# Down weights of the last eight chunks through a bf16 copy in DRAM, and other loads of the crossing in a new order

## The chip, the cores and the metric

The kernel runs on all 8 cores of one Trainium2 chip. Each core computes two of the sixteen sequences; nothing is exchanged. The time is the device time of the slowest core, in microseconds (us). PE is TensorE's matmul side, DVE VectorE, ACT ScalarE, POOL GpSimd, SP SyncE. DMAs are issued by POOL (the software queue, q0) and by SP (the hardware queue, q1); a load that changes f32 to bf16 on the way is issued by POOL.

## The reference

One encoder layer over (16, 2048, 1024), in f32:

```
a = rmsnorm(h);  q, k, v, zu, zv = split(a @ w_in)             # 512, 128, 128, 512, 512 columns
attn = windowed_gqa(q, k, v, sink)                              # blocks of 128, +-128 window, ALiBi
sgu  = gelu(zu) * (mix_128x128(layernorm(gelu(zv))) + b)        # per 128-token chunk
h = h + concat(rmsnorm(attn), rmsnorm(sgu)) @ w_out
c = rmsnorm(h);  gate, val = split(c @ w_up)                    # 2816 columns each
gate = conv over positions, width 3, centred, + bias            # needs one token to each side
h = h + (gelu(gate) * val) @ w_down                             # 2816 x 1024
h = h + (p @ w_ple_proj) * sigmoid(rmsnorm(h) @ w_ple_gate)
out = rmsnorm(h) * g_final
```

## The kernel before

A core has 4096 tokens: 32 blocks of 128, or 16 pairs (windows) of 256. The work is in two halves. The *mixing* half goes over the blocks (projections, attention, gating, output projection) and stores h to DRAM (`hmid`). The *MLP* half goes over the 16 windows w. A window has 22 chunks of 128 of the 2816 hidden columns: `U(w, ci)` is the two up projections of chunk ci (16 matmuls, gate and value), with taps and gelu on ACT and DVE, giving `uT`. Then `DN(n, half)` for each of the window's two blocks n runs 22 matmuls of 512 columns against the down weights `dn`, and `G` and `P3` do the embedding gate for the window before. The stretch where the halves meet is the crossing; window 0's first ten U chunks already stand in the end of the mixing half.

Each engine has its own written order of jobs. `FIRST` and `LAST` are the begin and the end of the mixing half, `STEADY` is one interval over a pair i = 0 to 14 in the middle, put together by `mixing`; `feeding` makes the order of the MLP half for all engines. An engine does its jobs strictly in this order, and stands still at each semaphore that is not there yet. SP's and POOL's jobs are mostly DMA issues. A DMA queue works through its packets in order.

Names that matter here:
- `up[gi, part]`: up weights in six groups of chunks (`UPG`, the last of three chunks, 19 to 21), loaded as bf16 by `LOAD_UP` on POOL; `SCALE_UP` multiplies each of 8 slices by a gain, 80 in all for the groups 0 to 4; `SCALE_UP5` does group 5 on DVE in window 0. Group 1's place in SBUF is not used by anything in the first half; group 0's place holds the first x blocks.
- `dn_a` (chunks 0 to 4) and `dn_b` (5 to 21): down weights, loaded by `LOAD_DN` on POOL in three parts, 1 (chunks 5 to 13), 0 (0 to 4), 2 (14 to 21), with a semaphore each, `dn_in[k]`. They overlap tiles of the mixing half, so they can't be loaded before its end. DN waits for part 0 first, then 1 at chunk 5 and 2 at chunk 14.
- `LOAD_A n` (SP) loads hA, block n of h; `NORM_A n` squares it on ACT (line 749) and scales it on POOL into `cb`; `TURN n` (SP, line 1197) transposes cb by DMA into `cT`, the input of U, and on DVE (lines 929, 931) copies one column at the border of two windows, the halo. `U(w, 0)` waits for the halo that comes with TURN of block 2w + 2. TURN 4 and TURN 5 overwrite window 0's cT, so they wait for its last U.
- `LOAD_R n` (SP) loads hR, the block to which DN's result is added. `LOAD_GFIN` (SP) loads the final gain, used first by FINAL of block 0. `LOAD_WG` (POOL) loads the gate weights wg and wp, `LOAD_PT` the transposed embedding; `SCALE_WG` on DVE uses wg from window 1's chunk 6 on.
- `LOAD_XT i` (POOL) loads the transposed x of pair i, two intervals ahead of `KV i`.

In the list of the mixing half a `LOAD_UP` place takes the next load from interval 4 on, and a `SCALE_UP` place takes a scaling if the loads are far enough ahead:

```
if i >= 4 and scales and 80 - len(scales) < 72 - 8 * len(fill):
    jobs.append(("SCALE_UP", *scales.pop(0)))
```

What is left goes to the end of the list, ahead of `LAST`: eight scalings, those of group 4, part 1.

Of the kernel before, what the change touches and what calls it, by code (L numbers as in the profile page):

```python
# [20 lines left out]
F32, BF16 = dt.float32, dt.bfloat16  # L21
# [15 lines left out]
RMS_EPS = 1e-6  # L37
LN_EPS = 1e-5
DNA = 5
LH = 16  # L40


STEADY = {
# [4 lines left out]
    "DVE": [("KV", 0), ("MIX", -2), ("LN_B", -1), ("MASK", -1, 0), ("MASK", -1, 1), ("Q", 0, 1), ("MIX", -1), ("MASK", -1, 2), ("OUT", -3),  # L48
            ("MASK", 0, 0), ("PV", -1), ("MASK", 0, 1), ("MASK", 0, 2), ("LN_A", 0), ("LN_B", 0), ("RB", 1), ("PV", 0), ("OUT", -2), ("LN_A", 1)],
    "POOL": [("LOAD_UP",), ("NORM_SGU", -2), ("SCALE_UP",), ("STATS", 1), ("SCALE_UP",), ("SCALE_UP",), ("NORM_SGU", -1), ("SCALE_UP",),  # L50
            ("SCALE_UP",), ("NORM_ATT", -1), ("SCALE_UP",), ("LN_A", 0), ("LOAD_XT", 2), ("SCALE_UP",), ("NORM_ATT", 0), ("LN_A", 1), ("SCALE_UP",)],
    "SP": [("STORE_H", -4), ("T", -2), ("LOAD_X", 4), ("STORE_H", -3), ("T", -1), ("LOAD_X", 5)],
}
FIRST = {
# [20 lines left out]
            ("LN_B", 4), ("MIX", 4), ("LN_A", 5), ("LN_B", 5), ("OUT", 2), ("LN_A", 6), ("MIX", 5), ("OUT", 3), ("LN_A", 7), ("LN_B", 6), ("OUT", 4),  # L75
            ("LN_B", 7)],
    "POOL": [("XT", 0), ("XT", 1), ("LOAD_WZ",), ("STATS0",), ("XT", 2), ("XT", 3), ("STATS1",), ("DIAG", 1), ("STATS", 2), ("XT", 4), ("XT", 5),
            ("NORM_ATT", 0), ("NORM_ATT", 1), ("STATS", 3), ("NORM_ATT", 2), ("XT", 6), ("XT", 7), ("NORM_ATT", 3), ("LN_A", 0), ("NORM_ATT", 4),
            ("LOAD_XT", 4), ("LN_A", 1), ("NORM_SGU", 0), ("LN_A", 2), ("NORM_SGU", 1), ("NORM_ATT", 5), ("NORM_ATT", 6), ("LN_A", 3),
            ("NORM_SGU", 2), ("LN_A", 4), ("NORM_SGU", 3), ("LN_A", 5), ("NORM_SGU", 4), ("NORM_SGU", 5), ("LN_A", 6), ("STATS", 4), ("LN_A", 7),  # L80
            ("LOAD_XT", 5)],
    "SP": [("SETUP_BIAS",), ("T", 0), ("T", 1), ("STORE_H", 0), ("T", 2), ("LOAD_X", 8), ("STORE_H", 1), ("T", 3), ("LOAD_X", 9), ("T", 4),
            ("STORE_H", 2), ("STORE_H", 3), ("T", 5), ("LOAD_X", 10), ("LOAD_X", 11), ("STORE_H", 4), ("LOAD_X", 12)],
}
# [15 lines left out]
            ("U_END", 0, 6), ("U", 0, 8), ("U_END", 0, 7), ("U_END", 0, 8), ("U", 0, 9)],  # L100
    "POOL": [("NORM_SGU", 28), ("NORM_SGU", 29), ("NORM_ATT", 29), ("NORM_A", 0), ("LN_A", 30), ("NORM_ATT", 30), ("NORM_A", 1), ("LN_A", 31),
            ("NORM_A", 2), ("NORM_SGU", 30), ("NORM_A", 3), ("NORM_SGU", 31), ("LOAD_UP", 5, 0), ("NORM_ATT", 31), ("LOAD_UP", 5, 1), ("LOAD_DN", 1),
            ("LOAD_DN", 0), ("LOAD_DN", 2)],
    "SP": [("LOAD_A", 0), ("T", 28), ("STORE_H", 26), ("STORE_H", 27), ("LOAD_A", 1), ("T", 29), ("LOAD_A", 2), ("TURN", 0), ("LOAD_A", 3),
            ("STORE_H", 28), ("TURN", 1), ("TURN", 2), ("TURN", 3), ("STORE_H", 29), ("STORE_H", 30), ("LOAD_A", 4), ("STORE_H", 31), ("LOAD_A", 5),
            ("LOAD_GFIN",)],
}
OF_PAIRS = ("KV", "RB", "Q", "STATS", "LOAD_XT")
BY_DMA = NBLK - 2
# [13 lines left out]
def mixing(engine):  # L123

    jobs = [("SETUP",)]
    own = set(FIRST[engine]) | set(LAST[engine]) | {("LOAD_X", n) for n in range(8)} | {(a, i) for a in ("STATS", "LOAD_XT") for i in range(4)}
    jobs += FIRST[engine]
    fill = [(gi, part) for gi in range(5) for part in range(2)]
    scales = [(gi, part, k) for gi in range(5) for part in range(2) for k in range(8)]
    for i in range(NPAIR - 1):  # L130
        for j in STEADY[engine]:
            if j[0] == "LOAD_UP":
                if i >= 4 and fill:
                    jobs.append(("LOAD_UP", *fill.pop(0)))
            elif j[0] == "SCALE_UP":
                if i >= 4 and scales and 80 - len(scales) < 72 - 8 * len(fill):
                    jobs.append(("SCALE_UP", *scales.pop(0)))
            else:
                at = j[1] + (i if j[0] in OF_PAIRS else 2 * i)
                if not (0 <= at < (NPAIR if j[0] in OF_PAIRS else NBLK)) or (j[0], at, *j[2:]) in own:  # L140
                    continue
                if j[0] in ("SC", "MASK") and j[2] not in keys_of(at):
                    continue
                jobs.append((j[0], at, *j[2:]))
    if engine == "POOL":
        while scales:
            jobs.append(("SCALE_UP", *scales.pop(0)))
    return jobs + LAST[engine]


def feeding(begun):

    jobs, due, count = [], [], [0]

    def later(k, *job):
        due.append((count[0] + k, job))

    def put(*job):
        jobs.append(job)
        name, n = job[0], job[1] if len(job) > 1 else None  # L160
        if name == "P3":
            later(1, "SQ_OUT", n)
            later(3, "FINAL", n)

    def flush():
        while any(k <= count[0] for k, _ in due):
            ready = [d for d in due if d[0] <= count[0]]
            for d in ready:
                due.remove(d)
                put(*d[1])  # L170

    def job(*j):
        flush()
        put(*j)
        count[0] += 1

    for w in range(NW):
        for ci in range(begun if w == 0 else 0, NFC):
            if ci == (10 if w == 0 else 4):
                put("LOAD_R", 2 * w)  # L180
                put("LOAD_R", 2 * w + 1)
                put("LOAD_PT", w)
            if ci == 3 and w >= 1:
                put("NORM_P", 2 * w - 2)
            if ci in (0, 1) and w > 0 and w + 2 < NW:
                put("LOAD_A", 2 * (w + 2) + ci)
            if ci in ((6, 12) if w > 0 else (14, 18)) and w + 2 < NW:
                put("NORM_A", 2 * (w + 2) + (ci in (12, 18)))
            if w == 0 and ci == 16:
                put("LOAD_WG")  # L190
            job("U", w, ci)
            if ci > 0:
                put("U_END", w, ci - 1)
            if ci == NFC - 1:
                put("U_END", w, ci)
            if w == 0 and 11 <= ci < 19:
                put("SCALE_UP5", ci - 11)
            if w == 1 and 6 <= ci < 14:
                put("SCALE_WG", ci - 6)
        u = 2 * w - 2  # L200
        if w == NW - 1:
            todo = [("TD", u), ("DN", u + 2, 0), ("DN", u + 2, 1), ("G", u, 0), ("G", u, 1), ("P3", u), ("TD", u + 1), ("DN", u + 3, 0),
                    ("DN", u + 3, 1), ("TD", u + 2), ("G", u + 1, 0), ("G", u + 1, 1), ("P3", u + 1), ("G", u + 2, 0), ("TD", u + 3),
                    ("G", u + 2, 1), ("P3", u + 2), ("G", u + 3, 0), ("G", u + 3, 1), ("P3", u + 3)]
        else:
            todo = [("TD", u), ("DN", u + 2, 0), ("TURN", u + 6), ("DN", u + 2, 1), ("G", u, 0), ("G", u, 1), ("P3", u), ("TD", u + 1),
                    ("DN", u + 3, 0), ("TURN", u + 7), ("DN", u + 3, 1), ("G", u + 1, 0), ("G", u + 1, 1), ("P3", u + 1)]
            todo = [j for j in todo if (w >= 1 or j[0] in ("DN", "TURN")) and j[1] < NBLK]
        for j in todo:

            if j[0] == "G" and j != ("G", NBLK - 2, 0):
                flush()
                put(*j)
                continue
            job(*j)
            if j[0] == "TD" and j[1] % 2 == 0 and j[1] < NBLK - 2:
                put("NORM_P", j[1] + 1)
            if j == ("TD", NBLK - 3):
                later(2, "NORM_P", NBLK - 2)
# [32 lines left out]
def build_nc():  # L252
# [192 lines left out]
    with ExitStack() as st:  # L445
# [16 lines left out]
        wq_in = [sem(f"wq_in{k}") for k in range(2)]  # L462
        wz_in = [sem(f"wz_in{k}") for k in range(2)]
        wout_in = [sem(f"wout_in{k}") for k in range(2)]
        up_in = {g: sem(f"up_in{g[0]}{g[1]}") for g in up}
        dn_in = [sem(f"dn_in{k}") for k in range(3)]
        wg_in, wp_in, ident_in, wsT_in, ind_in, gvec_in, dtab_in, sink_in, bsf_in, lng_in, lnb_in, convp_in, gfin_in, bslo_in = [
# [34 lines left out]
        def tensor_program(pe):  # L502
# [9 lines left out]
            for job in jobs["PE"]:  # L512
# [119 lines left out]
                elif name == "U":  # L632
# [6 lines left out]
                        c_ready(q, 2 * w + 1)  # L639
                        q.wait_ge(halo_done, halo[2 * w + 1] if w % WPS == WPS - 1 else halo[2 * w + 2])  # L640
                    if gi < 5:
                        q.wait_ge(up_scaled, 16 * gi + 16)
                    else:
                        q.wait_ge(up5_scaled, 16)
                    take(b, (tap_right, c + 1))
# [335 lines left out]
        def gpsimd_program(pool):  # L981
# [55 lines left out]
            for job in jobs["POOL"]:  # L1037
# [44 lines left out]
                        q.wait_ge(sgs_done, NBLK)  # L1082
                    pool.dma_start(up[gi, part], wup_d[gi, part].rearrange("k p n -> p k n")).then_inc(up_in[gi, part], 16)
                elif name == "LOAD_DN":
                    c0, c1 = ((0, DNA), (DNA, 14), (14, NFC))[job[1]]
                    q.wait_ge(*((out_made, NBLK) if job[1] == 2 else (uvz_made, NBLK)))
                    for b in range(4):
                        c_ready(q, b)
                    pool.dma_start(dn_a if job[1] == 0 else dn_b[:, c0 - DNA:c1 - DNA, :], wdn_d[c0:c1].rearrange("k p n -> p k n")).then_inc(dn_in[job[1]], 16)
                elif name == "SCALE_UP":  # L1090
                    gi, part, k = job[1:]
                    q.wait_ge(up_in[gi, part], 16)
# [46 lines left out]
        def sync_program(sp):  # L1139
# [7 lines left out]
            for job in jobs["SP"]:  # L1147
                name = job[0]
                if name == "SETUP":
# [7 lines left out]
                    sp.dma_start(lng_bc, lng_d.partition_broadcast(128)).then_inc(lng_in, 16)  # L1157
                    sp.dma_start(lnb_bc, lnb_d.partition_broadcast(128)).then_inc(lnb_in, 16)
                    sp.dma_start(convp, convp_d.rearrange("p (c f) -> p c f", f=4)).then_inc(convp_in, 16)
                elif name == "LOAD_X":  # L1160
                    load_x(job[1])
                elif name == "T" and job[1] < BY_DMA:
# [132 lines left out]
```

## Time and profile before

| | us |
|---|---|
| median of 3 runs | 1562.93 |
| lowest, highest | 1562.28, 1695.72 |
| the profiled execution, time | 1569.41 |
| its span, from the first to the last instruction, core 0 | 1567.2 |
| spans of the eight cores | 1551.3 to 1567.2 |

The profile is of one execution. Its engines' busy time is 1469.6 us on PE, 903.1 on DVE, 710.8 on ACT and 446.2 on POOL. In lines of the order of time the first number is the start, the second the duration, both in us from the span's start, and the brackets hold the idle time ahead and what ended it.

### The profile page before, as it was taken

To read this page: it belongs to the slowest core of one execution; us is meant where nothing else is said; L and a number is where in the kernel's file an instruction comes from. 1 tells how busy PE (TensorE), PEld (TensorE's weight loads), DVE (VectorE), ACT (ScalarE), POOL (GpSimd) and SP (SyncE) were. 2 spreads that over 40 slices of the span, in tenths; PEclk is the share of its full clock that TensorE was granted. 3 is DMA by queue.
4 is the path that set the end of the run, shared out by engine and by line. 5 is a ranking of instruction groups with operands and counts; after the bars stand their busy time and mean duration, and the time that the engine had idled before them with its cause. 6 is when DMAs were issued, how large, how long until landed. Compare 5 with 4: busy or idle time off the path is not lost.

```text
span 1566.9 us, 32642 instructions; the slowest of 8 cores (1551.3 to 1567.2 us)
## 1 busy us (share of the span) xinstructions
PE 1469.6 (94%) x10817; PEld 979.1 (62%) x10920; DVE 903.1 (58%) x1740; ACT 710.8 (45%) x1303; POOL 446.2 (28%) x814
## 2 busy tenths in 40 slices
PE   4899999999894699999999999999999999999996
PEld 3545555555473376675867768576675867758572
DVE  3766676766663175564745647465564745647464
ACT  3655765767632143352634425254352634425242
POOL 5545778877621011110111101011110111100101
PEclk9899999999997799999999999999999999999998
DMA  9549989997499914033231312223032230312122
GB/s 186 100 98 182 165 179 176 166 176 143 116 178 160 114 18 105 14 99 62 59 91 22 105 43 70 61 59 105 15 99 61 59 101 19 99 35 52 33 47 68
DMA packets 144661, 146.35 MB, mean 93 GB/s; under 512 B 103376, under 2 KB 117872, under 8 KB 143856
## 3 DMA queue, kind: packets, MB, share of 16 engines
q1 hardware_dynamic: 122496, 106.73, 27.6%
q0 software_dynamic: 22000, 37.54, 17.1%
q8 instruction: 90, 1.47, 0.4%
q14 instruction: 75, 0.61, 0.1%
HBM read 120.43 MB, written 33.55 MB: 98 GB/s over the span
## 4 chain that ended last, share of the span: by engine, by line
PE 69%; issue 8%; DVE 8%; POOL 6%; ACT 3%; DMA 3%; another core or an unknown queue 2%; DVEq 0%; POOLq 0%; ACTq 0%; SPq 0%
PE ps L660 20%; PE ps L651 15%; PE ps L647 15%; PE ps L669 7%; PE ps L630 3%; PE ps L596 3%; PE ps L556 2%; DVE t L938 2%; DVE hR L968 1%; DVE sg L965 1%; DMA wq<-w_q 1%; DMA x<-x 1%; ACT sg L780 1%; POOL upv L1094 1%
## 5 line engine op out<-in xcount | busy, mean ns | idle before, releaser
L647 PE MATMUL ps<-cT,upg 128*128 128x258 bf16 x2816 | 374.2, 274 | 2.6 <-DVE upv L820 2.6
L651 PE MATMUL ps<-cT,upv 128*128 128x256 bf16 x2816 | 364.6, 272 | 3.0 <-DVE uT L953 3.0
L660 PE MATMUL ps<-dn,uT 128*128 128x512 bf16 x1376 | 309.0, 383 | 32.0 <-DMA dn<-w_down 30.4
L758 ACT ACTIVATE t<-ps,convp 128x256 f32<-128x256 f32 x352 | 196.2, 561 | 244.3 <-PE ps L647 235.5
L647 PEld LDWEIGHTS ps<-cT,upg 128*128 128x128 bf16 x2816 | 275.0, 98 | 46.2 <-issue 2.8
L651 PEld LDWEIGHTS ps<-cT,upv 128*128 128x128 bf16 x2816 | 272.9, 97 | 42.3 <-issue 6.6
L987 POOL TENSOR_SCALAR ss<-ss 128x1 f32<-128x1 f32 (+1 forms) x112 | 21.8, 195 | 951.3 <-ACT db L771 398.6
L660 PEld LDWEIGHTS ps<-dn,uT 128*128 128x128 bf16 x1408 | 138.7, 99 | 196.4 <-issue 36.5
L938 DVE SCALAR_TENSOR_TENSOR t<-ps,convp,t 128x256 f32<-128x256 f32 x352 | 169.6, 482 | 104.1 <-ACT t L758 103.1
L940 DVE SCALAR_TENSOR_TENSOR t<-ps,convp,t 128x256 f32<-128x256 f32 x352 | 170.3, 484 | 38.0 <-DVE t L938 1.4
L765 ACT ACTIVATE ge<-t 128x256 bf16<-128x256 f32 x352 | 144.1, 409 | 58.3 <-DVE t L940 55.3
L780 ACT ACTIVATE sg<-ps 128x1024 f32<-128x1024 f32 x32 | 32.8, 1024 | 280.4 <-PE ps L669 280.2
L953 DVE TENSOR_TENSOR uT<-ge,ps 128x256 bf16<-128x256 bf16 x352 | 144.8, 411 | 7.9 <-ACT ge L765 7.3
L959 DVE TENSOR_TENSOR hR<-ps,hR 128x1024 f32<-128x1024 f32 x32 | 39.2, 1225 | 159.9 <-PE ps L660 159.9
L630 PE MATMUL ps<-wout,mT 128*128 128x512 bf16 x487 | 117.1, 384 | 4.7 <-DVE qT L858 1.3
L596 PE MATMUL ps<-wz,xT 128*128 128x512 bf16 x494 | 114.1, 383 | 3.4 <-ACT gvu L727 1.4
L669 PE MATMUL ps<-wg,dT 128*128 128x512 bf16 x496 | 114.9, 379 | 0.9
L720 ACT ACTIVATE E<-ps,rsx 128x1024 bf16<-128x1024 f32 x92 | 99.7, 1108 | 18.9 <-PE ps L571 15.2
L965 DVE SCALAR_TENSOR_TENSOR sg<-sg,ps 128x1024 f32<-128x1024 f32 x32 | 39.1, 1221 | 104.3 <-ACT sg L780 104.3
L596 PEld LDWEIGHTS ps<-wz,xT 128*128 128x128 bf16 x512 | 49.3, 99 | 63.6 <-issue 8.3
L669 PEld LDWEIGHTS ps<-wg,dT 128*128 128x128 bf16 x512 | 50.0, 98 | 60.6 <-issue 0.5
L630 PEld LDWEIGHTS ps<-wout,mT 128*128 128x128 bf16 x512 | 48.7, 99 | 62.6 <-issue 10.6
(116 smaller groups left out, 1500.5 us busy)
## 6 DMA issues: line engine op xcount, KB each, us to landing
hmid<-x SPq DMA_DIRECT2D x32, 512.0 KB, 6.9
hA<-hmid SPq DMA_DIRECT2D x32, 512.0 KB, 4.4
hR<-hmid SPq DMA_DIRECT2D x32, 512.0 KB, 4.6
out<-hR SPq DMA_DIRECT2D x32, 512.0 KB, 2.9
x<-x SPq DMA_DIRECT2D x26, 512.0 KB, 8.1
xT<-xT POOLq DMA_DIRECT2D x12, 512.0 KB, 8.7
upg<-w_up POOLq DMA_DIRECT2D x4, 1024.0 KB, 13.6
upv<-w_up POOLq DMA_DIRECT2D x4, 1024.0 KB, 14.3
```

Source lines behind the costliest of these rows:

```text
L596: mm = pe.matmul(ps(b + half), xT[:, k, ts], wz[half][:, k, :], start=k == 0, stop=k == 7)
L630: mm = pe.matmul(ps(b + half), mT_r[n % 2][:, k, :], wout[:, k, half * 512:half * 512 + 512], start=k == 0, stop=k == 7)
L647: mm = pe.matmul(ps(b)[:, 0:PW + 2], up[gi, 0][:, k, o:o + 128], cT[:, k, LH - 1:LH + PW + 1], start=k == 0, stop=k == 7)
L651: mm = pe.matmul(ps(b + 1)[:, 0:PW], up[gi, 1][:, k, o:o + 128], cT[:, k, LH:LH + PW], start=k == 0, stop=k == 7)
L660: mm = pe.matmul(ps(b), uT[:, ci, ts], dn_row(ci)[:, half * 512:half * 512 + 512], start=ci == 0, stop=ci == NFC - 1)
L669: mm = pe.matmul(ps(b), dT_of(n)[:, k, :], wg[:, k, half * 512:half * 512 + 512], start=k == 0, stop=k == 7)
L720: act.activation(E_r[(k - 1) % 4], ps(bank[job], 2), AF.Exp, scale=rsx_r[(kb // 2) % 4][:, 2 + kb % 2:3 + kb % 2]).then_inc(exp_done)
L758: act.activation(t1_r[c % 2], ps(bank[job])[:, 1:PW + 1], AF.Identity, scale=convp[:, ci, 1:2], bias=convp[:, ci, 3:4]).then_inc(tap_mid)
L765: act.activation(ge_r[c % 2], t1_r[c % 2], AF.Gelu_apprx_tanh).then_inc(ge_done)
L938: dve.scalar_tensor_tensor(t1, pg[:, 0:PW], convp[:, ci, 0:1], t1, ALU.mult, ALU.add).then_inc(tap_left)
L940: dve.scalar_tensor_tensor(t1, pg[:, 2:PW + 2], convp[:, ci, 2:3], t1, ALU.mult, ALU.add).then_inc(tap_right)
L953: dve.tensor_tensor(uT[:, ci, :], ge_r[c % 2], ps(bank["U", w, ci] + 1)[:, 0:PW], ALU.mult).then_inc(u_done)
```

## The change

1. A scratch tensor in DRAM, `w_down16`, holds chunks 14 to 21 of the down weights as bf16, with rows of 1024 + 32 elements of which 1024 are used. Four jobs `CAST` on POOL, one in each of the intervals 11 to 14 of the mixing half ahead of LOAD_XT, each copy two chunks from the f32 input into it.
2. `LOAD_DN 2` on POOL is gone. SP has `LOAD_DN16` in place of it: the same 8 chunks from the scratch tensor, with no change of type, after the same wait for the last OUT and one for the casts.
3. SP's order in the crossing: STORE_H 31 goes ahead of LOAD_A 4; then LOAD_DN16; then `HOLD 1`, a wait for the landing of chunks 5 to 13; only then LOAD_A 5. LOAD_R 0 and 1 (and LOAD_PT 0 on POOL) move from chunk 10 to chunk 20 of window 0, LOAD_GFIN from the crossing to chunk 6 of window 1.
4. NORM_A 4 and 5 move from the chunks 14 and 18 to 15 and 20, LOAD_WG from 16 to 19.
5. Group 1 of the up weights is loaded in `FIRST`, after POOL's cast of the last early x block; the groups then come in the order 1, 2, 0, 3, 4, and U's waits on `up_scaled` follow it.

```diff
+DNC = 14
+CAST_FROM = 11
+UP_ORDER = [1, 2, 0, 3, 4]
 STEADY "POOL":
-            ("SCALE_UP",), ("NORM_ATT", -1), ("SCALE_UP",), ("LN_A", 0), ("LOAD_XT", 2), ("SCALE_UP",), ("NORM_ATT", 0), ("LN_A", 1), ("SCALE_UP",)],
+            ("SCALE_UP",), ("NORM_ATT", -1), ("SCALE_UP",), ("LN_A", 0), ("CAST",), ("LOAD_XT", 2), ("SCALE_UP",), ("NORM_ATT", 0), ("LN_A", 1),
+            ("SCALE_UP",)],
 FIRST "POOL":
-            ("NORM_ATT", 0), ("NORM_ATT", 1), ("STATS", 3), ("NORM_ATT", 2), ("XT", 6), ("XT", 7), ("NORM_ATT", 3), ("LN_A", 0), ("NORM_ATT", 4),
+            ("NORM_ATT", 0), ("NORM_ATT", 1), ("STATS", 3), ("NORM_ATT", 2), ("XT", 6), ("XT", 7), ("LOAD_UP", 1, 0), ("NORM_ATT", 3),
+            ("LOAD_UP", 1, 1), ("LN_A", 0), ("NORM_ATT", 4), ...
 LAST "POOL":
-            ("LOAD_DN", 0), ("LOAD_DN", 2)],
+            ("LOAD_DN", 0)],
 LAST "SP":
-            ("STORE_H", 28), ("TURN", 1), ("TURN", 2), ("TURN", 3), ("STORE_H", 29), ("STORE_H", 30), ("LOAD_A", 4), ("STORE_H", 31), ("LOAD_A", 5),
-            ("LOAD_GFIN",)],
+            ("STORE_H", 28), ("TURN", 1), ("TURN", 2), ("TURN", 3), ("STORE_H", 29), ("STORE_H", 30), ("STORE_H", 31), ("LOAD_A", 4), ("LOAD_DN16",),
+            ("HOLD", 1), ("LOAD_A", 5)],
 mixing:
-    fill = [(gi, part) for gi in range(5) for part in range(2)]
-    scales = [(gi, part, k) for gi in range(5) for part in range(2) for k in range(8)]
+    loads = [(gi, part) for gi in UP_ORDER for part in range(2)]
+    fill = [g for g in loads if ("LOAD_UP", *g) not in own]
+    scales = [(*g, k) for g in loads for k in range(8)]
+            elif j[0] == "CAST":
+                if i >= CAST_FROM:
+                    jobs.append(("CAST", i - CAST_FROM))
 feeding:
-            if ci == (10 if w == 0 else 4):
+            if ci == (20 if w == 0 else 4):
                 put("LOAD_R", 2 * w)
                 put("LOAD_R", 2 * w + 1)
                 put("LOAD_PT", w)
-            if ci in ((6, 12) if w > 0 else (14, 18)) and w + 2 < NW:
-                put("NORM_A", 2 * (w + 2) + (ci in (12, 18)))
-            if w == 0 and ci == 16:
+            if ci in ((6, 12) if w > 0 else (15, 20)) and w + 2 < NW:
+                put("NORM_A", 2 * (w + 2) + (ci in (12, 20)))
+            if w == 0 and ci == 19:
                 put("LOAD_WG")
+            if w == 1 and ci == 6:
+                put("LOAD_GFIN")
 build_nc:
+    wdn16_d = nc.dram_tensor("w_down16", [NFC - DNC, 128, D + 32], BF16, kind="Internal").ap()[:, :, 0:D]
 tensor_program:
-                        q.wait_ge(up_scaled, 16 * gi + 16)
+                        q.wait_ge(up_scaled, 16 * UP_ORDER.index(gi) + 16)
 gpsimd_program:
-                    c0, c1 = ((0, DNA), (DNA, 14), (14, NFC))[job[1]]
-                    q.wait_ge(*((out_made, NBLK) if job[1] == 2 else (uvz_made, NBLK)))
+                    c0, c1 = ((0, DNA), (DNA, DNC))[job[1]]
+                    q.wait_ge(uvz_made, NBLK)
+                elif name == "CAST":
+                    c = job[1]
+                    pool.dma_start(wdn16_d[2 * c:2 * c + 2], wdn_d[DNC + 2 * c:DNC + 2 * c + 2]).then_inc(w16_cast, 16)
 sync_program:
+                elif name == "LOAD_DN16":
+                    q.wait_ge(out_made, NBLK)
+                    q.wait_ge(w16_cast, 16 * (NFC - DNC) // 2)
+                    sp.dma_start(dn_b[:, DNC - DNA:NFC - DNA, :], wdn16_d.rearrange("k p n -> p k n")).then_inc(dn_in[2], 16)
+                elif name == "HOLD":
+                    q.wait_ge(dn_in[job[1]], 16)
```

## Rows read from the trace of the kernel before

**Rows 1.** The page: 40 equal slices of the span, busy share in tenths

```profile
PE   4899999999894699999999999999999999999996
...
DMA  9549989997499914033231312223032230312122
```

**Rows 2.** Waits of PE, core 0: line waited for, us in total, times, longest

```profile
PE ps L660 <- DMA dn<-w_down: 31.8, 2, 22.7
...
PE ps L647 <- DVE upv L820: 2.6, 1, 2.6
```

**Rows 3.** PE in order of time, core 0; the last row from the chain

```profile
494.77 5.49 PE L660 MATMUL ps<-dn,uT 128*128 128x512 bf16 x13 [9.17 <-DMA dn<-w_down]
522.94 18.21 PE L660 MATMUL ps<-dn,uT 128*128 128x512 bf16 x73 [22.68 <-DMA dn<-w_down]
540.98 1.06 PE L647 MATMUL ps<-cT,upg 128*128 128x258 bf16 x8
...
580.16 9.44 PE ps L660 x43
```

**Rows 4.** Windows: us, busy of PE, PEld, DVE, ACT, POOL, PE clock, DMA share, GB/s

```profile
351.50:376.00 24.50, 23.97 (x199) 13.81 (x201) 17.69 (x29) 16.42 (x24) 19.21 (x37) 1.00 1.07 159
...
541.00:1567.00 1026.00, 1007.61 (x7195) 704.62 (x7239) 581.82 (x1152) 422.23 (x872) 141.04 (x253) 1.00 0.24 63
```

**Rows 5.** POOL in order of time, core 0: its DMA issues in the crossing

```profile
441.45 1.86 POOL L1089 DMA_DIRECT2D dn<-w_down  x2
454.24 0.88 POOL L1089 DMA_DIRECT2D dn<-w_down  x1 [10.94 <-issue]
...
472.29 0.61 POOL L1097 DMA_DIRECT2D wg<-w_pg  x1
```

**Rows 6.** DMA issues of core 0: KB written, us from issue to landing

```profile
dn<-w_down POOLq DMA_DIRECT2D x1, 2304.0 KB, 44.5
...
dn<-w_down POOLq DMA_DIRECT2D x1, 2048.0 KB, 68.6
...
wg<-w_pg POOLq DMA_DIRECT2D x1, 2048.0 KB, 65.9
...
dn<-w_down POOLq DMA_DIRECT2D x1, 1280.0 KB, 51.8
```

**Rows 7.** Queues (packets, MB, share): 478 to 486; 455 to 462 twice; 541; 518

```profile
q0 software_dynamic: 655, 1.31, 106.1%
...
q1 hardware_dynamic: 345, 1.26, 59.2%
q0 software_dynamic: 370, 0.29, 40.8%
...
q1 hardware_dynamic: 529, 1.90, 53.2%
...
q1 hardware_dynamic: 126, 0.03, 48.7%
```

**Rows 8.** POOL in order of time, core 0: LN_A 0

```profile
71.94 0.19 POOL L987 TENSOR_SCALAR lst<-lst 128x1 f32<-128x1 f32 x1 [8.08 <-DVE lst L889]
```

**Rows 9.** Order of time: halo copies of cores 0, 4; core 4's issue; core 3's PE

```profile
509.72 0.18 DVE L931 COPY cT<-cT 128x8 bf16<-128x8 bf16 x1 [21.84 <-DMA cT<-cb]
...
534.25 0.18 DVE L931 COPY cT<-cT 128x8 bf16<-128x8 bf16 x1 [42.98 <-DMA cT<-cb]
...
489.09 30.18 SPq L1197 DMA_TRANSPOSE cT<-cb  x2
...
523.27 1.88 PE L647 MATMUL ps<-cT,upg 128*128 128x258 bf16 x8 [6.22 <-DVE cT L931]
```

**Rows 10.** xT: its loads on the page; an issue; KV of that pair

```profile
xT<-xT POOLq DMA_DIRECT2D x12, 512.0 KB, 8.7
...
345.94 0.65 POOL L1032 DMA_DIRECT2D xT<-xT  x1
...
371.87 1.04 PE L530 MATMUL ps<-xT,wkv 128*128 128x256 bf16 x8
```

More of the change, by code:

```diff
@@ L77 @@
     "POOL": [("XT", 0), ("XT", 1), ("LOAD_WZ",), ("STATS0",), ("XT", 2), ("XT", 3), ("STATS1",), ("DIAG", 1), ("STATS", 2), ("XT", 4), ("XT", 5),
-            ("NORM_ATT", 0), ("NORM_ATT", 1), ("STATS", 3), ("NORM_ATT", 2), ("XT", 6), ("XT", 7), ("NORM_ATT", 3), ("LN_A", 0), ("NORM_ATT", 4),
-            ("LOAD_XT", 4), ("LN_A", 1), ("NORM_SGU", 0), ("LN_A", 2), ("NORM_SGU", 1), ("NORM_ATT", 5), ("NORM_ATT", 6), ("LN_A", 3),
-            ("NORM_SGU", 2), ("LN_A", 4), ("NORM_SGU", 3), ("LN_A", 5), ("NORM_SGU", 4), ("NORM_SGU", 5), ("LN_A", 6), ("STATS", 4), ("LN_A", 7),
-            ("LOAD_XT", 5)],
+            ("NORM_ATT", 0), ("NORM_ATT", 1), ("STATS", 3), ("NORM_ATT", 2), ("XT", 6), ("XT", 7), ("LOAD_UP", 1, 0), ("NORM_ATT", 3),
+            ("LOAD_UP", 1, 1), ("LN_A", 0), ("NORM_ATT", 4), ("LOAD_XT", 4), ("LN_A", 1), ("NORM_SGU", 0), ("LN_A", 2), ("NORM_SGU", 1),
+            ("NORM_ATT", 5), ("NORM_ATT", 6), ("LN_A", 3), ("NORM_SGU", 2), ("LN_A", 4), ("NORM_SGU", 3), ("LN_A", 5), ("NORM_SGU", 4),
+            ("NORM_SGU", 5), ("LN_A", 6), ("STATS", 4), ("LN_A", 7), ("LOAD_XT", 5)],
     "SP": [("SETUP_BIAS",), ("T", 0), ("T", 1), ("STORE_H", 0), ("T", 2), ("LOAD_X", 8), ("STORE_H", 1), ("T", 3), ("LOAD_X", 9), ("T", 4),
@@ L464, in build_nc @@
         wout_in = [sem(f"wout_in{k}") for k in range(2)]
+        w16_cast = sem("w16_cast")
         up_in = {g: sem(f"up_in{g[0]}{g[1]}") for g in up}
```

## The prediction

> **What bounds the kernel now.** I read the page's slices first [rows 1]. PE's digit is 9 nearly everywhere; the stretch that is not, besides the start, is slices 13 and 14, between the token-mixing half and the MLP half (the crossing): PE falls to 4 and 6 while the DMA digits are 9. The list of waits says what PE waited for: down weights twice, 31.8 us in all, and once for scaled up weights, 2.6 us [rows 2]. In order of time [rows 3]: the first MLP window's U work ends at 485.6 (494.8 less 9.2), PE waits 9.2 us for the first down chunks, runs 13 matmuls, waits 22.7 us for the last eight chunks, and starts the second window at 541.0. Everything after that is PE alone, 1007.6 busy of 1026 us, and so is a mixing interval before, 24.0 of 24.5 [rows 4]. What happens elsewhere is hidden unless it reaches PE, and the change is worth what it takes from the stretch before 541.
>
> Why the weights are late: all of them stand in one queue, in order. POOL issues up group 5, then the down chunks 5 to 13 and 0 to 4 from 441.4 on, and 14 to 21 at 454.2 [rows 5]. With the landing times [rows 6] they land at 486.0 (5 to 13), 494.2 (0 to 4) and 522.8 (14 to 21). Beside them SP loads hA 4 and 5, gfin, hR 0 and 1 in the other queue.
>
> **The price of a packet.** With the cast loads alone, 655 packets took 106.1% of 16 engines in 8 us, 207 ns each. Mixed, SP's 4 KB packets cost 192 ns and the small cast packets 124; SP's 4 KB packets alone cost 145 [rows 7]. The DMA engines are full, so to move a load is to trade time with another.
>
> **The change, part by part.**
>
> *Up group 1 early.* Two issues of 0.93 us [rows 5] on POOL, ahead of NORM_ATT 3 and LN_A 0. LN_A 0 had waited 8.1 us for VectorE [rows 8], and the DMA digits of slices 2 and 3 are 5 and 4 [rows 1], which hides the transfer. Lower bound 0, upper bound the two issues, +2. I take 0. In the mixing loop the load list gets two entries shorter and the scalings come one interval earlier; by the list's own rule eight scalings are still left for its end, as before, so nothing is gained there.
>
> *The casts.* Four DMAs of two chunks (256 packets), an issue of 0.93 us each on POOL in the last four intervals. 256 x 207 ns / 16 = 3.3 us of all engines, in intervals where the two loads of group 4 (1024 packets each) fall away. POOL is busy 19.2 of 24.5 us where PE is 24.0 [rows 4]; that slack hides the issue. Cost 0; upper bound 4 x 0.93 us, if POOL's slack were gone. This holds if the packets are spread over 16 engines; see rival E.
>
> *The last eight chunks as bf16 on SP.* 1024 packets of 2 KB without a cast. No row shows one. Bounds: half of a plain 4 KB packet, 73 ns, and the cast packet, 207 ns, so 4.6 to 13.2 us of all engines. I take 100 ns, 6.4 us: it is the plain kind, but its fixed part does not halve. It leaves the software queue behind chunks 0 to 4 and goes out at about 450, so it lands by about 475, under U work. The 22.7 us wait goes, and with it one restart of the clock: the 73 matmuls took 18.2 us where later ones take 0.2195 us each [rows 3], 16.0, so 2.2 more.
>
> *What the first wait becomes.* Ahead of the end of chunks 5 to 13 there fall away hA 5, gfin, hR 0 and 1: 512 packets x 172 ns (between 145 and 192) / 16 = 5.5 us. There come 6.4. So those chunks land about as before, at 486. Then HOLD opens, and hA 5, hR 0 and hR 1 go out: 384 packets, 24 on each engine, beside the rest of chunks 0 to 4, 24 x 172 ns = 4.1 us more for these at most. They land at 494 to 498; DN starts at 496. U ends at 483, as the 2.6 us wait for up group 5 goes: hA 5, gfin and hR no longer share its time. DN takes 13 matmuls in 5.5 us (the clock has fallen) and 75 at 0.2195, 22 us, to 518. The wait is 13 us in place of 2.6 + 9.2 + 22.7. ScalarE stands at NORM_A 5 until hA 5 lands at about 491.5, so the last two U chunks are ready by about 498; DN reaches them at 502, which hides that, and would no longer if DN started before 492. The later hR 0 and gfin are covered too: DVE adds hR 0 only after DN's first block, and gfin is used after window 1's DN.
>
> *What is late next.* U(1, 0) needs the halo from TURN 4, a DMA transpose that SP issues when window 0's U ends. On core 3, where the weights came earlier, this is already the last wait: DN done at 517, U(1, 0) at 523.3 after 6.2 us for cT. The halo copies stand at 509.7 on core 0, 24 us after U's end, and at 534.3 on core 4, 45 us after the issue [rows 9]. From 518 to 523 a 256 B packet of the transpose costs 309 ns [rows 7] beside the big packets of the gate weights, which on core 0 land at 538.2 [rows 5, 6]. After the change the transpose, issued at 484 to 488, stands behind 24 packets per engine of hA 5, hR 0 and hR 1 and begins at about 498, just when the gate weights begin too. The bounds are 484 + 24 = 508 and 484 + 45 + 10 (the place behind) = 539. I take 527, above the middle, because it meets the gate weights from its first packet on, and because the slowest core counts. U(1, 0) starts at 527.5 in place of 541.0.
>
> A 256 B packet cost 309 ns beside the big ones [rows 7]. The Trainium skill (DMA: Bandwidth & Descriptors, Queues, rings and completion order) says that an engine takes its queues in turn, a packet of each. By that rule alone the transpose meets the eight gate packets of its engine in its first eight turns and is through some 10 us after it starts, and the sum would be DN's end, rival C. The row speaks for the longer time, and the sum goes by the row.
>
> **The sum.** 541.0 - 527.5 = 13.5 us; 1569.4 - 13.5 = 1555.9. The profiled execution is 6.5 us over the median of the runs, 1562.9. The runs don't show how much of that lies in the crossing, so I carry half, 3 us: **1553 us**, 0.6% below the median.
>
> **Rivals.**
> - *A, the forecast*: the halo decides on the slowest core. For it: core 3 [rows 9]. Result 1543 to 1562. Chance 0.54.
> - *B, everything is recovered*: chunks 0 to 4 by 485, the transpose as on core 0 or quicker. Then 31.8 + 2.6 goes, and 4.8 of low clock (2.6 on the first 13 matmuls, 2.2 on the 73): 1569.4 - 39.2 = 1530.2, less 3 = 1527. Against it: the DMA digit is 9 there. Chance 0.08.
> - *C, DN's end decides*: the halo comes before 518. Then 541 - 518 = 23, so 1546, less 3 = 1543; with DN at 490, 1538. Chance 0.15.
> - *D, SP is held too long*: if the bf16 packets cost 207 ns, chunks 5 to 13 land at 493, the transpose is issued at 495 and, with core 4's 45 us, the halo comes at 540 or later: 1565 to 1573. Chance 0.08.
> - *E, slower*: the casts fall on few engines. A cast is a copy of [2, 128, 1024]. If the engines are shared out by its outer 2, two of them carry 128 packets each: 128 x 207 ns = 26.5 us. The xT load behind it in the same queue takes 8.7 us to land and is issued 25.9 us before KV uses it [rows 10]; so it is 26.5 + 8.7 - 25.9 = 9.3 us late, in the three intervals that have one: +28, 1581. It decides from 17 us of cast per engine on. Against it: the scratch rows have one pitch through both chunks, so the two dimensions can be one of 256. The Trainium skill (DMA: Bandwidth & Descriptors, Why a DMA increments its semaphore by 16 and not by 1) says that the number of engines is the largest up to 16 that divides the slowest dimension, so 2 or 16 here; no DMA in this trace has an outer 2. Chance 0.08.
> - *F, as A, but the mixing half loses some us* to the early load or the casts' issues: 1556 to 1564. Chance 0.07.
>
> **Numbers.** The time is A's, 1553. The range 1540 to 1567 holds A, F, nearly all of C and part of D, about 0.8; it leaves out B, E and the edges of C and D. Two per cent, about what a measurement of this kernel can tell from no change, is 31 us: faster than 1531.7 comes only from B, 0.05; slower than 1594 only from E where it costs half as much again, 0.02; within, 0.93.
>
> **What would show it.** Right: no PE wait for down chunks in the middle of DN; a first wait of 10 to 15 us from near 483; U of window 1 after a cT wait, at 520 to 535; mixing intervals of 24.5 us as before. Wrong: DN before 488 and the second window before 515 (B, C); the last eight chunks landing after 500; PE waiting for uT behind ScalarE at NORM_A 5 (D); KV waiting for xT from 350 on, or a cast that takes over 17 us to land (E); or a second window that starts early and then stalls on hA 6 or the gate weights, which would give the gain back later.

## The result and the profile after

| | before | changed |
|---|---|---|
| median of 5 runs, us | 1562.93 | 1555.45 |
| lowest, highest | 1561.72, 1695.72 | 1554.26, 1557.25 |
| profiled execution, time | 1569.41 | 1557.25 |
| its span | 1567.2, core 0 | 1555.5, core 6 |

The ratio is 0.9937, with a 95% interval of 0.9914 to 0.996: the kernel is faster by 0.6%, which is less than 2%. Now and then a run of either kernel comes out some per cent longer, with a lower clock on the cores of one half of the chip, as the 1695.72; such runs are left out of every ratio below.

The page after, its header, the slices and the line of the down matmuls (DN):

```profile
span 1555.5 us, 32646 instructions; the slowest of 8 cores (1538.2 to 1555.5 us)
...
PE   4889999999887899999999999999999999999996
...
DMA  9859998877489603132230322314132230311122
...
L672 PE MATMUL ps<-dn,uT 128*128 128x512 bf16 x1376 | 308.1, 382 | 17.1 <-DMA dn<-w_down 8.7
```

The dip of the crossing, 4 and 6 in [rows 1], is now 8 and 7. DN's idle time is 17.1 us, of which the wait for weights is 8.7. The list of waits of PE on the same core, 6, from 470 to 560:

```profile
PE ps L672 <- DMA dn<-w_down: 8.7, 1, 8.7
PE ps L672 <- DVE uT L965: 6.8, 3, 5.8
PE ps L659 <- DVE upv L832: 2.5, 1, 2.5
```

Against [rows 2], the two waits for down weights have become one; the wait for up group 5 is still there; and a wait for `uT` of 6.8 us is new. PE in order of time, as [rows 3]:

```profile
486.44 1.06 PE L659 MATMUL ps<-cT,upg 128*128 128x258 bf16 x8 [2.45 <-DVE upv L832]
...
500.60 5.25 PE L672 MATMUL ps<-dn,uT 128*128 128x512 bf16 x18 [8.68 <-DMA dn<-w_down]
511.67 0.58 PE L672 MATMUL ps<-dn,uT 128*128 128x512 bf16 x1 [5.83 <-DVE uT L965]
512.99 0.58 PE L672 MATMUL ps<-dn,uT 128*128 128x512 bf16 x1 [0.73 <-DVE uT L965]
513.82 16.02 PE L672 MATMUL ps<-dn,uT 128*128 128x512 bf16 x66 [0.25 <-DVE uT L965]
529.67 1.06 PE L659 MATMUL ps<-cT,upg 128*128 128x258 bf16 x8
```

DN starts at 500.6, stops in its middle for `uT`, and the second window follows straight on it at 529.7, with no wait for the halo. What follows is as before: 1555.5 - 529.7 = 1025.8 us, against 1026 in [rows 4]. So the comparison is again one of the stretch ahead of the second window.

The same core of the kernel before had these two rows, from the order of time of its PE (core 0 stands in [rows 3]):

```profile
494.13 4.32 PE L660 MATMUL ps<-dn,uT 128*128 128x512 bf16 x13 [6.96 <-DMA dn<-w_down]
521.85 18.94 PE L660 MATMUL ps<-dn,uT 128*128 128x512 bf16 x73 [23.40 <-DMA dn<-w_down]
```

From the end of U (494.13 - 6.96 = 487.2) to the second window (540.6) it took 53.4 us; now it takes 529.7 - 491.9 = 37.8. The difference, 15.7, is 21.7 less of waiting for weights (30.4 to 8.7) and 6.8 more for `uT`, with 0.8 less for the matmuls. U ends 4.7 us later than before on this core, which leaves 11.0; the spans of core 6 differ by 1566.9 - 1555.5 = 11.4.

### The profile page after: what moved, and what is told of

Read it like the earlier page. It is cut to its first block, busy times and chain, and to the rows that moved or that the text cites. A ratio compares the mean times of both kernels' runs of the same rounds, so it can differ in the third digit from the quotient of the medians.

```text
span 1555.5 us, 32646 instructions; the slowest of 8 cores (1538.2 to 1555.5 us)
## 1 busy us (share of the span) xinstructions
PE 1466.6 (94%) x10817; PEld 977.8 (63%) x10920; DVE 902.8 (58%) x1740; ACT 711.1 (46%) x1303; POOL 448.6 (29%) x817
## 4 chain that ended last, share of the span: by engine, by line
PE 65%; issue 9%; POOL 7%; DVE 7%; DMA 6%; ACT 4%; DVEq 0%; POOLq 0%; ACTq 0%; SPq 0%
PE ps L672 19%; PE ps L663 15%; PE ps L659 14%; PE ps L681 7%; PE ps L608 3%; DMA dn<-w_down 3%; PE ps L642 2%; DMA wq<-w_q 1%; PE ps L568 1%; DVE hR L980 1%; DVE t L950 1%; DVE sg L977 1%; POOL upv L1109 1%; DMA hA<-hmid 1%; ACT sg L792 1%
## 5 line engine op out<-in xcount | busy, mean ns | idle before, releaser
L672 PE MATMUL ps<-dn,uT 128*128 128x512 bf16 x1376 | 308.1, 382 | 17.1 <-DMA dn<-w_down 8.7
L792 ACT ACTIVATE sg<-ps 128x1024 f32<-128x1024 f32 x32 | 32.8, 1024 | 280.4 <-PE ps L681 280.2
```

What stands on the lines that cost most here:

```text
L672: mm = pe.matmul(ps(b), uT[:, ci, ts], dn_row(ci)[:, half * 512:half * 512 + 512], start=ci == 0, stop=ci == NFC - 1)
```

## What holds the changed kernel: three rows

**hA 5.** ScalarE stands until this load lands, and the last two chunks of `uT` stand behind it. ScalarE and SP of core 6, in order of time:

```profile
508.42 1.06 ACT L761 ACTIVATE cb<-hA 128x1024 bf16<-128x1024 f32 x1 [19.90 <-DMA hA<-hmid]
```

```profile
456.40 0.51 SPq L1178 DMA_DIRECT2D dn<-w_down  x1
489.35 0.33 SPq L1209 DMA_DIRECT2D hA<-hmid  x1
489.73 0.94 SPq L1229 DMA_DIRECT2D hR<-hmid  x2
492.00 18.15 SPq L1218 DMA_TRANSPOSE cT<-cb  x1
```

HOLD lets hA 5 go at 489.35, when chunks 5 to 13 are in; it lands at 508.3, 18.9 us later. The queues say why. First 470 to 482, where the bf16 copy (2 KB packets) and the cast load of chunks 5 to 13 share the engines; then 496 to 504, where hA 5 and hR (4 KB) share them with the gate weights (16 KB written by each packet). Columns: packets, MB, share of 16 engines.

```profile
q0 software_dynamic: 584, 1.20, 67.5%
q1 hardware_dynamic: 584, 1.20, 36.2%
...
q0 software_dynamic: 97, 1.23, 85.7%
q1 hardware_dynamic: 97, 0.37, 16.9%
```

In both the two queues moved the same number of packets, so each got one for one. The Trainium skill (DMA: Bandwidth & Descriptors, Queues, rings and completion order) says that an engine takes its queues in turn, a packet of each; by that rule the trace agrees, with 584 to 584 and 97 to 97. A packet of the software queue takes 0.857 x 16 x 8 / 97 = 1.13 us here (the gate weights and the last of chunks 0 to 4), so hA 5 and hR moved at 97 packets in 8 us where the bf16 copy had 584 in 12.

Core 1 of the same execution shows the other case. There HOLD opened at 477.5, 14.3 us ahead of DN's start instead of 11.3; hA 5 met mostly the 2 KB packets of chunks 0 to 4 (of the 990 packets of both queues from 477 to 489 only 27 had 8 KB or more), landed at 488.7, and DN ran through:

```profile
491.80 20.83 PE L672 MATMUL ps<-dn,uT 128*128 128x512 bf16 x88 [7.67 <-DMA dn<-w_down]
```

Core 1 is the shortest core, 1538.2. The seven others had a longest `uT` wait of 3.2 to 5.8 us.

**The halo.** It came at 509 to 517 on all cores, before DN's end. DVE of core 6:

```profile
517.42 0.18 DVE L943 COPY cT<-cT 128x8 bf16<-128x8 bf16 x1 [3.66 <-DMA cT<-cb]
```

The landing times of core 6, one row for each (KB written, us from issue to landing):

```profile
dn<-w_down POOLq DMA_DIRECT2D x1, 2304.0 KB, 41.4
...
dn<-w_down SPq DMA_DIRECT2D x1, 2048.0 KB, 33.2
wg<-w_pg POOLq DMA_DIRECT2D x1, 2048.0 KB, 31.9
...
dn<-w_down POOLq DMA_DIRECT2D x1, 1280.0 KB, 51.2
```

The gate weights, issued at 480.5, land at 512.4. SP's queue holds hA 5 and two hR, 24 packets on each engine, ahead of the transpose, so its 256 B packets meet few of the gate packets. From 512.4 to 516 the same queue moved 704 packets, nearly all of them of 256 B, in 105.1% of 16 engines, 86 ns each on the mean:

```profile
q1 hardware_dynamic: 704, 0.35, 105.1%
```

The halo follows the gate weights by 5 us.

**The weights.** The bf16 copy landed at 489.6, chunks 0 to 4 at 500. A bf16 packet took 0.362 x 16 x 12 / 584 = 119 ns, and a cast packet beside it 222.

## The experiments

Theory 1: DN's end decides, and what holds DN is first chunks 0 to 4, then hA 5 and (where the transposes come early) the transposes, through the gate weights' large packets. Theory 2, the prediction's: the halo decides. Further open: what each part of the change is worth alone, and whether the early load or the casts cost time in the mixing half. Each ratio is against runs of the kernel before on the same chip.

### hA 5 ahead of the bf16 load

```
-  ("LOAD_A", 4), ("LOAD_DN16",), ("HOLD", 1), ("LOAD_A", 5)],
+  ("LOAD_A", 4), ("LOAD_A", 5), ("LOAD_DN16",), ("HOLD", 1)],
```

> The changed kernel with LOAD_A 5 right behind LOAD_A 4, ahead of LOAD_DN16 and HOLD. Theory H (hold): DN's stall in its middle (uT, 6.8 us on core 6, 3 to 6 on the others) is there because hA 5 is issued only after HOLD and then meets the 16 KB packets of the gate weights (18.9 us to land). Then the uT wait goes to 0, DN starts at most 1.5 us later, and the second window starts 6 to 8 us earlier (about 522 on core 6): 1548 us. Rival V (volume): DN's end is set by how much the queues carry, and the gain comes back as a later start of DN: 1554 to 1556.

Measured: 1554.46 in the profiled run; 1564.89, 1570.86 and 1670.14 in the others, too few comparable runs for a ratio. In the profile DN has no wait for `uT` on any core, and seven cores span 1534 to 1543. Core 3 spans 1552.9, by this row:

```profile
505.44 21.82 PE L672 MATMUL ps<-dn,uT 128*128 128x512 bf16 x88 [19.00 <-DMA dn<-w_down]
```

The `uT` stall was hA 5's, and it goes. On core 3 the transposes are issued at 486.5, with hA 5 no longer ahead of them and with chunks 0 to 4 still on their way; these need 62.6 us to land, where they needed 49.9 to 51.6 in the changed kernel. That the transposes delay them is a reading of the order here; the kernel below in which the first transpose waits for these chunks tests it.

### No HOLD

The changed kernel without the job `("HOLD", 1)`.

> The changed kernel without HOLD: hA 5, hR 0 and hR 1 follow the bf16 load at once. Theory H: no uT wait. DN starts up to 4 us later (384 more packets of 4 KB ahead of chunks 0 to 4). TURN 4 now has nothing ahead of it in its queue and meets the gate weights' big packets as in the kernel before, where the halo came 24 to 45 us after the issue: second window at 515 to 532, 1548 to 1558 us, with a cT wait ahead of U on some cores. Rival (HOLD has no part in the early halo): halo by 515, no cT wait, second window at 521 to 524, 1548 us.

Measured: ratio 1.0014 (0.9985 to 1.0043). Without HOLD nothing is left of the gain. The cores fall into two kinds, with spans of 1533 to 1539 and of 1555 to 1559. PE of core 1, then DVE of core 1, then PE of core 6:

```profile
512.14 21.47 PE L672 MATMUL ps<-dn,uT 128*128 128x512 bf16 x88 [26.59 <-DMA dn<-w_down]
...
525.62 0.18 DVE L943 COPY cT<-cT 128x8 bf16<-128x8 bf16 x1 [31.64 <-DMA cT<-cb]
...
487.10 20.67 PE L672 MATMUL ps<-dn,uT 128*128 128x512 bf16 x88 [3.18 <-DMA dn<-w_down]
```

On core 1 the first transpose was issued at 485.6 and its halo came 40 us later; chunks 0 to 4 needed 69.6 us to land. Its queues from 496 to 504:

```profile
q0 software_dynamic: 85, 0.92, 80.2%
q1 hardware_dynamic: 86, 0.02, 2.0%
```

One for one again, but the partners are now a 256 B packet and a packet of up to 16 KB: 86 transpose packets in 8 us. On core 6 the chunks landed by 487, soon after the transposes' issue at 484.0, and the gate weights at 500.0. Up to 500 its two queues went one for one as well (100 to 102 packets from 496 on); of the 1527 packets that SP's queue moved in the same 8 us, 1255 fall after 502, with the gate weights gone. Both sides suffer on core 1, the chunks too, and turns of one packet each don't explain that: the 85 packets there are fewer than the 97 above. Why stays open.

### No early load of up group 1

`UP_ORDER` back to 0 to 4, and the two `LOAD_UP` out of `FIRST`.

> The changed kernel without the early load of up group 1 (order 0 to 4 as before). In the profile of the changed kernel the weight loads of PE run 0 to 7 us later than before in the mixing half, part of it from before 60 us, part between 70 and 215 us. Theory S (start-up differs from run to run): the early load costs nothing, 1555 us. Rival E (the early load costs 1 to 3 us between 70 and 100 us): 1552 to 1554 us, and PE's 600th weight load no later against its 400th than in the kernel before.

Measured: ratio 1.0072 (1.0039 to 1.0105), from two of five runs, and it can't be put down to the edit. In both runs two cores had a mean granted clock of 0.97, the others 0.984 to 0.991, and the slowest core was one of the two. In the profiled one it is core 3, at 1566.6: from 100 to 155 us its granted clock was 0.81, where core 3 of the changed kernel has 1.00. The six other cores span 1533.5 to 1545.5, no more than in the changed kernel. Cores 0, 5 and 6 wait 5.3 to 6.1 us for an x block, until 359 to 362, where the casts now stand beside the loads of group 4; the changed kernel had one such wait, of 5.7 us on core 2. Whether the early load makes room for the casts stays open.

### Only the bf16 copy

The kernel before, with the casts, and the last eight chunks as bf16 at the end of SP's crossing list; no HOLD, no early load, no load moved.

> The kernel before with the casts and the bf16 load on SP alone (last in SP's crossing list, after gfin): no HOLD, no moved loads, no early group. Theory: the second DN wait (22.7 us) goes; DN starts at 494 to 498 and ends by 518; then the halo decides, as TURN 4 has nothing ahead of it: second window at 518 to 532, a cT wait on most cores, 1550 to 1560 us. Rival (the moved loads carry the gain): the last eight chunks land after 500 and DN still stalls in its middle on dn, 1560 us or more.

Measured: ratio 1.0059 (1.0028 to 1.009), slower. Core 6, the slowest at 1572.2, PE and then DVE:

```profile
518.98 17.62 PE L670 MATMUL ps<-dn,uT 128*128 128x512 bf16 x74 [23.84 <-DMA dn<-w_down]
541.00 5.60 PE L670 MATMUL ps<-dn,uT 128*128 128x512 bf16 x14 [4.39 <-issue]
...
538.54 0.18 DVE L941 COPY cT<-cT 128x8 bf16<-128x8 bf16 x1 [41.13 <-DMA cT<-cb]
```

The second wait is gone, and the first has become as long as it was. The transposes met the gate weights, as on core 1 without HOLD. The DVE row shows a further price of a late halo: DVE stood 41 us at the copy, its next job is to add DN's result to hR, and PE went on only when that was done. So Theory 2's halo has a part here, 4.4 us on this core, and the wait for chunks 0 to 4, 23.8 us, has the larger one.

### The changed kernel again, on another chip

> The changed kernel once more, beside its variants on this chip: 1554 to 1557 us, DN stalled in its middle on uT by 3 to 7 us on most cores, halo copies at 509 to 518.

Measured: 1552.68, 1554.36, 1639.32 and 1691.18. In the profiled execution, 1554.36, the longest `uT` stall of a core is 0 to 4.8 us and over 3 us on cores 1 and 3 only; the slowest core, 1, is one of them. Halos come at 509 to 524. On core 7 the halo, at 523.8, came after DN's end, and PE waited 1.9 us for it: there the halo did decide. Core 4 waited 6.1 us and core 7 5.2 us for an x block.

### Gate weights after the transposes' input

hA 5 ahead, as above, and

```
-  if w == 0 and ci == 19:
+  if w == 1 and ci == 0:
       put("LOAD_WG")
...
+  c_ready(q, 4)        # in LOAD_WG, on POOL
+  c_ready(q, 5)
```

> The kernel of hA5_early, and LOAD_WG waits for the landing of TURN 4 and 5. Theory X: the gate weights' 16 KB packets and the 256 B packets of the transposes, together, are what is slow (on cores where they overlap, some 25 of 16 KB packets went through in 4 us where 35 to 40 do without transposes, and chunks 0 to 4 landed at 505 to 512). Then TURN 4 lands by 497 on all cores, no core's DN starts after 498, the gate weights land by about 512, the second window starts at 512 to 518 on every core: 1540 to 1546 us. Rival V (volume: chunks 0 to 4 are late whatever stands beside them): one or more cores with DN after 503, 1552 us or more.

Measured: ratio 0.991 (0.9881 to 0.994), median 1549.85. DN starts at 490.9 to 499.7, the halo comes at 492.7 to 501.1 on all cores, within 10.3 us of the issue. PE and DVE of the slowest core, 4:

```profile
499.74 21.04 PE L672 MATMUL ps<-dn,uT 128*128 128x512 bf16 x86 [5.51 <-DMA dn<-w_down]
...
501.10 0.18 DVE L943 COPY cT<-cT 128x8 bf16<-128x8 bf16 x1 [4.60 <-DMA cT<-cb]
```

Without the gate weights beside it the transpose is quick and the chunks are not held back. Core 4 owes its place to the mixing half: it had waited 6.9 us for an x block there.

### Gate weights in small packets

hA 5 ahead, the gate weights where they were, as eight DMAs with packets of 2 KB:

```
-  pool.dma_start(wg, rows(wpg_d, 0, 8, D)).then_inc(wg_in, 16)
+  for k in range(8):
+      pool.dma_start(wg[:, k, :], wpg_d[:, k * D:(k + 1) * D]).then_inc(wg_in, 16)
```

> The kernel of hA5_early with the gate weights in eight DMAs of 2 KB packets in place of one of 16 KB packets; same bytes, same place. Theory X in its narrow form (the size of the packet does it): transposes run beside them at the rate they have beside the down weights, TURN 4 lands within 20 us of its issue on every core, no core's DN starts after 500, 1542 to 1548 us. Rival (any cast load beside a transpose does it): cores with the halo 28 us or more after the issue and DN after 503, as in hA5_early.

Measured: ratio 0.9906 (0.9881 to 0.9931), median 1547.99. The same bytes at the same place, in smaller packets, and all cores start DN at 488 to 499.5. Queues of core 2 from 496 to 504:

```profile
q0 software_dynamic: 622, 1.13, 83.0%
q1 hardware_dynamic: 614, 0.50, 26.0%
```

This is the run that tells most: SP's queue moves 614 packets in 8 us where it moved 97 or 86 beside the large ones, while the software queue still moves 1.13 MB. It is the packet size, not the bytes.

### The first transpose waits for chunks 0 to 4

hA 5 ahead, and in TURN of block 4, on SP:

```
+  if n == 4:
+      q.wait_ge(dn_in[0], 16)
```

> The kernel of hA5_early, and TURN 4 waits for the landing of chunks 0 to 4. Theory X: chunks 0 to 4 are no longer held up by the transposes on any core (DN at 488 to 498), but TURN 4 now starts beside the gate weights: halo 20 to 30 us after DN's start, so a cT wait of 0 to 8 us ahead of the second window, 1542 to 1552 us. Rival V: DN after 503 on some core all the same, 1553 us or more.

Measured: ratio 0.9893 (0.9864 to 0.9923), median 1547.16. DN starts at 488.9 to 499.6 on all cores; the halo comes at 507 to 518.5, still ahead of DN's end, so the held transpose costs nothing. It confirms that the transposes were what held chunks 0 to 4 back, and which of the two sides has to be protected here: the chunks, not the halo. This ratio and the two before it are against the kernel before; against the kernel with hA 5 ahead, from which all three start, there are only the profiles to compare.

### The early load alone

Only `UP_ORDER` and the two `LOAD_UP` in `FIRST`.

> The kernel before with the early load of up group 1 alone (loads and scalings in the order 1, 2, 0, 3, 4). Forecast of the prediction's step: no cost and no gain, 1561 to 1565 us; PE's weight loads 400 to 600 take as long as before within 2 us. Rival: 1 to 3 us lost there, 1564 to 1566 us.

Measured: ratio 0.9992 (0.9973 to 1.0011). No cost and no gain can be seen, as its term in the sum said.

### The casts alone

The kernel before with the four casts, their result unused.

> The kernel before with the four casts added in the mixing half and their result used by nothing; chunks 14 to 21 still loaded with a cast on POOL. In runs with the casts ScalarE waited 5 to 7 us for an x block in one of the intervals 11 to 13 on up to four cores (without them at most 2.6 us). Theory K (the casts do this, standing beside the x load): the same here on two to four cores, second DN wait as before, 1562 to 1568 us, 0 to 0.4% slower. Rival (the early load or the new order has to do with it): no x wait over 3 us, 1562 us.

Measured: ratio 1.0033 (1.001 to 1.0057), 5 us. The row of the casts on core 6, and the waits of ScalarE for x blocks on core 7 from 100 to 440:

```profile
w_down<-w_down POOLq DMA_DIRECT2D x4, 512.0 KB, 8.4
```

```profile
ACT junk L701 <- DMA x<-x: 12.3, 6, 8.3
```

A cast lands in 8.4 us here, in 6.9 to 9.4 on the eight cores, so rival E is out: on two engines it would take over 26 by the prediction's estimate. The Trainium skill (DMA: Bandwidth & Descriptors, Why a DMA increments its semaphore by 16 and not by 1) has the number of engines follow from the slowest dimension. With 2 as that dimension two engines would carry the cast, and this trace does not agree; that the two dimensions went as one of 256 would fit both rule and trace, but no view here shows it. The casts are not free, however: five of eight cores had one wait of 5 to 8 us for x, where the kernel before had none over 1.6.

### The order alone

The changed kernel with chunks 14 to 21 cast on the way by POOL, last, as before; so without the casts and the bf16 copy.

> The changed kernel with chunks 14 to 21 loaded with a cast on POOL as before (last in the software queue, no casts, no bf16 load); HOLD, the moved loads and the early group stay. With bf16_only (0.6% slower than before) it makes the square of the two parts. Theory X: HOLD's loads stand ahead of the transposes, but chunks 14 to 21 now share the engines with hA 5 and hR and land by 500 to 508 without the transposes beside them: second DN wait 3 to 10 us in place of 22.7, second window at 524 to 532, 1550 to 1560 us. Rival (the bf16 path carries the gain): last chunks after 512, 1562 us or more.

Measured: ratio 1.0021 (0.999 to 1.0052). Core 4, the slowest:

```profile
524.83 17.55 PE L672 MATMUL ps<-dn,uT 128*128 128x512 bf16 x74 [33.70 <-DMA dn<-w_down]
```

The second wait grows from 23 to 34 us (18.9 to 30.1 on the other cores): chunks 14 to 21, issued at the end of the queue, need 74.8 us. With them out of the software queue the order gains; without that it doesn't.

### All of it together

The kernel with the gate weights after the transposes' input, and each cast issued earlier in its interval, right behind `("STATS", 1)` and not just ahead of the xT load.

> The kernel of wg_after with the casts moved ahead in their interval, behind STATS 1, where ScalarE has just read its x blocks. Theory K: no x wait over 3 us on any core, slowest core some 3 us earlier than wg_after's where such a wait fell on it: 1543 to 1547 us. Rival (the place in the interval has no part): x waits of 5 to 7 us on some core as before, 1548 us.

Measured: median 1546.24 (1544.86 to 1547.92, and once 1613.01), ratio 0.9886 (0.9859 to 0.9912) against the kernel before: by the ratios some 18 us less than the kernel before and some 8 less than the changed one. No core waits for an x block between 100 and 440. PE's waits on the slowest core, 3, and its DN:

```profile
PE ps L672 <- DMA dn<-w_down: 10.8, 1, 10.8
...
PE ps L659 <- DVE upv L832: 2.5, 1, 2.5
```

```profile
498.79 20.61 PE L672 MATMUL ps<-dn,uT 128*128 128x512 bf16 x88 [10.81 <-DMA dn<-w_down]
```

What is left in the crossing is the first wait, for chunks 0 to 4, and up group 5. Whether the earlier place of the casts did anything is not shown. The interval overlaps with that of the kernel with the casts in their old place (0.9881 to 0.994). That one had an x wait of 6.9 us on its slowest core, but its DN began at 499.7 there, and here, without such a wait, it begins at 498.8 on the slowest core. And the kernel whose transpose waits for chunks 0 to 4, with the casts in their old place, had only one x wait in its profile, of 2.3 us.

## Why the prediction was right, and where it was not

The time, 1553 for 1555.45, the range and the forecast of no change over 2% hold. The cause given for it does not: the forecast was rival A, the halo decides, and what happened is rival C, DN's end decides, with DN's end later than C had it. That the number came out all the same is luck, as two errors cancelled. By the steps:

- **The second wait goes.** Right on every core. The price of a bf16 packet, 100 ns, was 119, inside its bounds. Its landing, 475, was 489.6. It was issued at 456.4 and not at 450, and its own packets had been reckoned as if they ran nearly alone, while they took turns with the cast packets for 33 us.
- **Cast, engines, early load.** No spread over two engines, right. Early load 0, right (0.9992). Casts 0, wrong in size: 5 us alone (1.0033), with x waits that POOL's slack does not cover, since it is SP's x load that comes late beside them. In the changed kernel one core of eight had such a wait over 5 us, 5.7 on core 2, whose span was 0.7 us under the slowest; the slowest, core 6, had four, 4.7 us in all.
- **The first wait.** 13 from 483 was forecast; it was 8.7 from 491.9 on core 6 and 8.7 from 489.1 on core 0. The wait for up group 5 stayed, 2.5 us, though hA 5, gfin and hR were out of its way, and it stands at 2.5 in the last kernel above too: it was an error to lay it to them. What ends it was not tried. The rest of U's delay was there before the crossing: on core 6 the last output matmuls of the mixing half came 6.3 us later than before (450.5 for 444.2), and on the others between 0.9 us earlier and 3.8 later. I have no run that ties this to one part.
- **hA 5 at about 491.5, the last two chunks of `uT` hidden.** This step failed. hA 5 landed at 508.3. It was priced as 4 KB packets at 172 ns each, next to a queue of the same kind; what stood beside them were packets of 1.13 us on the mean, one for each of its own. The stall was 6.8 us, and the run with hA 5 ahead removed it on all cores. The prediction did name PE waiting for `uT` as a sign, but under rival D, for another reason.
- **The halo at 527.** Wrong by 10 us or more: 509 to 517.4. The 309 ns of [rows 7] were real, and so was the halo 40 us after the issue without HOLD. But the place behind hA 5 and hR, for which the prediction added 10 us, is what kept the transpose off the gate weights. The row of 309 ns comes from a stretch in which nothing stood ahead of the transposes in SP's queue, and was carried to one in which three loads did. By the rule of turns the prediction had the transpose through at about 508 and DN's end deciding, rival C; that was nearer.
- **The second window at 527.5.** 526.2 on core 0, 529.7 on core 6. The forecast had DN's end at 518, hidden under the halo at 527. With DN's start 4.6 us later and the stall of 6.8 it is 518 + 4.6 + 6.8 = 529.4, within 0.3 us of core 6. So a halo 10 us too late stood in the sum where DN's end, reckoned 12 us too early, should have been: two wrong terms of opposite sign.
- **The 3 us carried for the profiled execution.** It was 12.2 us between the profiled executions and 7.5 between the medians, so 4.7 of the profile's difference was its own; half of 6.5 was a fair share.

The early load, the casts, the bf16 copy with its casts and the order, each without the rest, are worth 0.9992, 1.0033, 1.0059 and 1.0021, none of them a gain, and the changed kernel is at 0.9937. The gain is in their meeting: the copy empties the software queue, and HOLD, by which hA 5 and hR stand ahead of the transposes, keeps these off chunks 0 to 4. The expected gain of removing 31.8 us of waits went to the first wait that remains (8.7), to the `uT` stall (6.8) and to a later start.

## What to carry to other kernels

When two DMA queues share the engines, count the turns, not the bytes: a small or urgent load beside a queue of 16 KB packets moves at one packet for each of theirs, so cut the large ones into 2 KB packets or let them start later. A load that is taken away from a queue lets the one behind it meet other neighbours, so ask for each moved load what stands beside it at its new time. Where a sum comes out right, look at its terms in the trace all the same: here the halo was off by 10 us and DN's end by 12, and repairing what had gone wrong gave another 8 us.

## What the runs showed of the hardware

- In stretches in which both queues had work they moved packets one for one whatever their sizes: 584 to 584 (2 KB each), 97 to 97 (up to 16 KB, and 4 KB), 85 to 86 (up to 16 KB, and 256 B). From 518 to 523 of the kernel before it was 126 of SP's queue [rows 7] to 41, so equal turns are not the whole account.
- A transpose by DMA took 86 ns for a 256 B packet in a stretch where it was nearly alone; beside the gate weights the halo came 40 us after the issue, and the cast load beside them slowed too, from 51 to 69.6 us. That the slowing is mutual is not explained by the turns.
- Plain 2 KB packets took 119 ns beside cast packets that took 222 for the same 2 KB written.
- From the issue of hA 5 on core 6, at 489.35, to 492.5 SP's queue moved no packet: the first packets of this load ran some 3 us after its issue.
